# Spreading bias, mask and norm-weight rows over the partitions with VectorE's stream shuffle in place of one-row matmuls

## The chip, the cores and the metric

The kernel runs on the 8 cores of one Trainium2 chip. Each core computes 64 of the 512 tokens, reads all weights itself, and writes its own 64 x 1024 slice of the output. There is no traffic between the cores. The metric is the device time of the slowest core, in microseconds (us).

## The reference, cut to what matters

```python
h = rms_norm(x, pre_mix_g)
proj = h @ w_in                                   # q | k | v | u_pool | u_conv | gate logits
attn = moba_attention(q, k, v, rel_bias) @ w_attn_o        # own and past blocks, T5 bias
pool = pool_mixer(u_pool, w_pool_g, pool_scale) @ w_pool_o # trailing means, windows 2/4/8/16
conv = conv_module(u_conv, ...) @ w_conv_o        # GLU, causal depthwise conv 31, LayerNorm, swish
gates = sigmoid(g_logits + b_gate)                # three gates of 1024 channels each
merged = gates[0] * attn + gates[1] * pool + gates[2] * conv
x = x + rms_norm(merged @ w_out, post_mix_g)
h = rms_norm(x, pre_ffn_g)
x = x + rms_norm((silu(h @ W_gate) * (h @ W_up)) @ w_ffn_out, post_ffn_g)
```

D_MODEL is 1024, SEQ 512, D_FF 2816; everything is float32. With 512 tokens and blocks of 256, every past block is selected, so attention is causal attention with a bias that depends on the distance.

## The kernel before, in words

Each engine has one program written out by hand in order; semaphores join them, and no planner stands behind it.

**The weight stream.** SyncE's queue loads the transposed input `x_keys`, the key and value weights, and then the list `STREAM`: 61 chunks, of 1 MB mostly (768 KB in the third feed-forward unit, 512 KB for the last two, `down_end`). They go round a ring of 15 slots in SBUF. Chunk c waits until TensorE has counted `chunk_used` up to c - 14, so it is issued when the chunk 15 places before it has been used. TensorE's `chunk(c)` waits for the landing of chunk c. The order of `STREAM` is the order of the projections: q, conv, pool, gate_pool, gate_conv, gate_attn, branch (the three output projections), out, three feed-forward units (gate and up), down.

**TensorE.** First keys and values for all 512 tokens, each product as three matmuls of split operands (L697 to L713). Then `unit` and `near_unit` (L667 and L765 are their matmuls) take chunk by chunk the projections of the core's own tokens. A product of 64 tokens with 1024 columns is two matmuls of 512 columns, one into the lower and one into the upper 64 partitions of a PSUM bank (`halves`); a chunk of 1 MB is four such matmuls. Each float32 matmul shows as two records in the trace. Between the projections stand the transposes, the scores (L822), the transposes of the probabilities (L829), the pool product (L836), the mean and the variance of the convolution's LayerNorm as matmuls (L841, L848), attention times values (L856) and the spread of the LayerNorm's factor (L864).

**The rows.** Eleven vectors of 512 numbers have to stand on all partitions: six halves of the gate bias, two halves each of `post_mix_g` and `post_ffn_g`, and the mask of the padded keys. GpSimd loads them into `rows` (L322, on partitions 0, 32, 64 and 96) when the values' matmuls are done. TensorE spreads a row by a matmul with one input partition, a column of ones times the row. The mask goes into bank 7 (L804), where ScalarE (L405) and VectorE (L557) add it to the attention bias. `gate_unit` writes the gate bias into the bank first (`row_halves`, L780: two matmuls) and accumulates the projection on it. `post_mix_g` is spread behind the branch projections and copied out by ScalarE (L454), `post_ffn_g` behind the first sum of squares (L465).

**The stretch from the scores to the branches.** VectorE takes the maxima of the scores (L569), multiplies its half of the convolution's taps (`conv_taps`, L243, 64 x 31 products on each partition), scales the probabilities (L576, L577), sums the taps of both halves (L581) and adds `b_dw` (L584). GpSimd computes the pool's sums first (L326 to L336) and then the other half of the taps, for which it waits on all four scores, since its buffer lies over the keys. TensorE has behind the pool product a wait for `y_made` (the summed taps) ahead of the mean's matmuls, and only behind them the gate_conv projection. ScalarE takes the tanh of a gate straight from its bank (L425).

The two lines on TensorE around which the order changes are:

```python
pe.wait_ge(y_made, 2)                    # mean matmuls, L841, then
gate_unit("gate_conv", bank[2], R_GATE + 4)
```

## Time and profile before

| | us |
|---|---|
| median of 3 runs (221.44 to 222.16) | 221.62 |
| the profiled execution, device time | 219.48 |
| its span, slowest core (core 3) | 217.6 |
| spans of the 8 cores | 215.9 to 217.6 |
| TensorE busy, core 3 | 205.1 (94%) |
| VectorE busy | 58.8 (27%) |
| ScalarE busy | 46.7 (21%) |
| GpSimd busy | 28.1 (13%) |
| moved by DMA | 68.15 MB, 313 GB/s over the span |

The span goes from the first to the last instruction of a core. A busy TensorE is not one at its peak: the mean granted clock of core 3 is 0.874 of full speed, and matmuls overlap in the records. Busy shares are averages over stages; which wait ends last in a stage has to be read from the timeline and the chain of waits. DMA transfers are followed by their time from issue to landing.

### The profile page before, as it was taken

The numbers are of one execution on the slowest core, as the hardware profiler recorded it, in microseconds if no ns is written. First come the engines' busy times: TensorE is split into PE (matmuls) and PEld (weight loads), VectorE is DVE, ScalarE is ACT, GpSimd is POOL, SyncE is SP. The second block draws the span as 40 slices with busy tenths as digits, with TensorE's granted clock in tenths as the row PEclk, the third lists the DMA queues.
The fourth block names the chain that finished last, engine by engine and source line by source line (L and its number), as shares of the span: only waits on it lengthen the run. The fifth ranks groups of instructions, "written<-read, shape, count | busy, mean of one in ns | idle before, by whom it ended". The sixth has DMA issues, their size and how long they took to land.

```text
span 217.6 us, 2170 instructions; the slowest of 8 cores (215.9 to 217.6 us)
## 1 busy us (share of the span) xinstructions
PE 205.1 (94%) x863; PEld 100.5 (46%) x863; DVE 58.8 (27%) x112; ACT 46.7 (21%) x93; POOL 28.1 (13%) x43
## 2 busy tenths in 40 slices
PE   7799999999999997599999998999999999999991
PEld 7578888678635434226533232233233244333320
DVE  0479642570003599500101410401011011100003
ACT  3679243210604511401301021201001011100001
POOL 7000793100300570001000000101000000000001
PEclk9999999999999999679888888678888888888886
DMA  5999999999899999999999999999999999999701
GB/s 133 277 314 349 352 337 349 340 328 319 280 320 355 328 343 324 342 349 346 351 331 346 348 339 339 333 336 334 355 346 314 332 356 339 345 339 340 252 17 48
DMA packets 12870, 68.15 MB, mean 313 GB/s; under 512 B 1747, under 2 KB 2748, under 8 KB 6076
## 3 DMA queue, kind: packets, MB, share of 16 engines
q1 hardware_dynamic: 12224, 67.78, 92.6%
q0 software_dynamic: 256, 0.09, 0.4%
q10 hardware_dynamic: 380, 0.14, 0.3%
q8 instruction: 7, 0.11, 0.2%
q14 instruction: 3, 0.02, 0.1%
HBM read 67.74 MB, written 0.27 MB: 312 GB/s over the span
## 4 chain that ended last, share of the span: by engine, by line
PE 55%; issue 30%; DVE 9%; DMA 2%; POOL 1%; ACT 1%; POOLq 0%; DVEq 0%; SPq 0%
PE bank L667 22%; PE bank L765 5%; PE bank L707 4%; PE bank L710 4%; PE bank L713 3%; PE bank L697 3%; PE bank L698 3%; PE bank L699 3%; DVE taps L243 3%; DMA kv_raw<-in_w_k_dram 2%; PE bank L856 2%; DVE y_conv L581 2%; PE bank L822 2%; PE bank L780 1%; DVE prob L577 1%
## 5 line engine op out<-in xcount | busy, mean ns | idle before, releaser
L667 PE MATMUL bank<-ring,xT 128*64 128x512 f32 (+1 forms) x192 | 48.2, 672 | 0.2 <-DVE xT L635 0.2
L667 PEld LDWEIGHTS bank<-ring,xT 128*64 128x64 f32 x192 | 16.2, 160 | 29.8 <-issue 29.8
L667 PE MATMUL bank<-ring,h_own 128*64 128x512 f32 (+1 forms) x128 | 27.8, 592 | 0.0
L667 PE MATMUL bank<-ring,ffT 128*64 128x512 f32 x88 | 23.6, 701 | 0.0
L667 PEld LDWEIGHTS bank<-ring,h_own 128*64 128x64 f32 x128 | 9.5, 147 | 18.8 <-issue 17.8
L508 DVE TENSOR_TENSOR kv_lo<-kv_raw,kv_hi 128x512 fp32r<-128x512 f32 x16 | 13.3, 837 | 17.0 <-ACT kv_hi L368 16.8
L667 PEld LDWEIGHTS bank<-ring,ffT 128*64 128x64 f32 x88 | 7.0, 156 | 14.8 <-issue 14.8
L368 ACT ACTIVATE kv_hi<-kv_raw 128x512 fp32r<-128x512 f32 x16 | 10.0, 628 | 15.9 <-PE bank L699 6.8
L697 PE MATMUL bank<-kv_hi,x_hi 128*128 128x512 f32 x32 | 13.1, 409 | 0.0
L699 PE MATMUL bank<-kv_hi,x_lo 128*128 128x512 f32 x32 | 12.5, 390 | 0.0
L698 PE MATMUL bank<-kv_lo,x_hi 128*128 128x512 f32 x32 | 12.5, 390 | 0.0
L707 PE MATMUL bank<-x_hi,kv_hi 128*128 128x512 f32 x32 | 9.7, 428 | 1.3 <-ACT kv_hi L368 1.3
L765 PE MATMUL bank<-ring,h_own 128*96 128x512 f32 (+1 forms) x32 | 10.8, 490 | 0.0
L710 PE MATMUL bank<-x_hi,kv_lo 128*128 128x512 f32 x32 | 9.2, 412 | 0.0
L314 POOL TENSOR_TENSOR ss<-ss,sq 128x512 f32<-128x512 f32 x6 | 9.1, 1512 | 0.5
L473 ACT ACTIVATE ff_tanh<-bank,stat 128x512 f32<-128x512 f32 (+1 forms) x3 | 2.0, 652 | 32.0 <-PE bank L667 20.8
L351 POOL TENSOR_TENSOR stat<-stat 128x1 f32<-128x1 f32 x1 | 0.6, 568 | 63.6 <-DVE stat L619 63.6
L667 PE MATMUL bank<-ring,mixT 128*64 128x512 f32 x32 | 8.6, 702 | 0.0
L713 PE MATMUL bank<-x_lo,kv_hi 128*128 128x512 f32 x32 | 8.6, 390 | 0.0
L707 PEld LDWEIGHTS bank<-x_hi,kv_hi 128*128 128x128 f32 x32 | 6.3, 204 | 3.2 <-issue 2.0
L765 PEld LDWEIGHTS bank<-ring,h_own 128*96 128x96 f32 x32 | 5.1, 163 | 5.6 <-issue 4.9
L425 ACT ACTIVATE gate<-bank 128x512 f32<-128x512 f32 x3 | 1.8, 598 | 26.4 <-PE bank L667 26.4
(158 smaller groups left out, 202.8 us busy)
## 6 DMA issues: line engine op xcount, KB each, us to landing
ring<-in_down_dram SPq DMA_DIRECT2D x10, 1024.0 KB, 21.7
ring<-in_ff_gate_dram SPq DMA_DIRECT2D x8, 1024.0 KB, 15.2
ring<-in_ff_up_dram SPq DMA_DIRECT2D x8, 1024.0 KB, 14.5
ring<-in_gate_pool_dram SPq DMA_DIRECT2D x4, 1024.0 KB, 31.6
ring<-in_gate_conv_dram SPq DMA_DIRECT2D x4, 1024.0 KB, 30.7
ring<-in_gate_attn_dram SPq DMA_DIRECT2D x4, 1024.0 KB, 22.0
ring<-in_branch_dram SPq DMA_DIRECT2D x4, 1024.0 KB, 21.1
ring<-in_out_dram SPq DMA_DIRECT2D x4, 1024.0 KB, 18.2
```

The costliest lines, as they stand in the source:

```text
L243: return engine.tensor_tensor(taps[c][:, :, :], windows, w, ALU.mult)
L314: pool.tensor_tensor(ss[:, :], ss[:, :], sq[:, k, :], ALU.add).then_inc(sq_added, 1)
L368: act.activation(kv_hi[:, i % KV_STAGE, :], kv_raw[:, i, :], ACT.Copy).then_inc(w_hi_made, 1)
L508: dve.tensor_tensor(kv_lo[:, i, :], kv_raw[:, i, :], kv_hi[:, i % KV_STAGE, :].bitcast(F32), ALU.subtract)\
L667: ins = pe.matmul(dst[64 * h:64 * h + 64, 0:n], lhsT, w[:, h * n:(h + 1) * n], start=start, stop=stop)
L697: pe.matmul(dst, a_hi, b_hi, start=start, stop=False)
L698: pe.matmul(dst, a_hi, b_lo, start=False, stop=False)
L699: return pe.matmul(dst, a_lo, b_hi, start=False, stop=stop)
L707: pe.matmul(bank[p][:, :], w_hi[p], x_hi[:, k, :], start=k == 0, stop=False)
L710: pe.matmul(bank[p][:, :], kv_lo[:, k, p * P:(p + 1) * P], x_hi[:, k, :], start=False, stop=False)
L713: ins = pe.matmul(bank[p][:, :], w_hi[p], x_lo[:, k, 0:SEQ], start=False, stop=k == KT - 1)
L765: ins = pe.matmul(dst[0:NEAR_TOK, 0:n], near[k], w[:, i, :], start=k == 0, stop=k == KT - 1)
```

## The change

The one-row matmuls go. Three tensors replace `rows`: `pad` (the mask, four copies), `gate_rows` and `gain_rows`. GpSimd zeroes the target tile (`pad_mask`, `gate`, `gain_mix`, `gain_ffn`), then a DMA puts a row on partitions 0, 32, 64 and 96, and VectorE's `stream_shuffle` with the index list `[0] * 32` copies the first partition of each group of 32 to the other 31, in place. VectorE adds the projection in the bank to the spread bias (`gate_sum`), and ScalarE takes the tanh in SBUF.

The mask is loaded at the start of the kernel, the gate rows where `rows` was loaded, and the norm weights after the taps have been summed. GpSimd does its half of the taps ahead of the pool's sums and without the wait for the scores (its buffer lies elsewhere now). On TensorE the mean's matmuls move behind gate_conv, the variance's between the two halves of attention, and the spread of the LayerNorm's factor into the middle of gate_attn. The waits for `v_made` now stand at the scores, one for each pair, and the wait for `bias_made` goes. `gate_attn` is summed on VectorE ahead of the shuffles of the norm weights and of `convT`.

```diff
@@ gpsimd
             link(pool.memset(pool_w[:, :, :], 0.0))
+            link(pool.memset(pad_mask[:, :], 0.0))
+            for r in range(4):
+                pool.dma_start(pad_mask[32 * r:32 * r + 1, :], pad_in[r:r + 1]).then_inc(pad_full, 16)
...
             pool.wait_ge(kv_step, 2 * KT)
+            link(pool.memset(gate[:, :, :], 0.0))
             for r in range(4):
-                pool.dma_start(rows[32 * r:32 * r + 1, :, :], rows_in[r:r + 1]).then_inc(rows_full, 16)
+                pool.dma_start(gate[32 * r:32 * r + 1, :, :], gate_rows_in[r:r + 1]).then_inc(gate_rows_full, 16)
+
+            pool.wait_ge(conv_u_made, 1)
+            conv_taps(pool, 0).then_inc(taps_made, 1)
...
-            pool.wait_ge(conv_u_made, 1)
-            pool.wait_ge(score_full, PAIRS)
-            conv_taps(pool, 0).then_inc(taps_made, 1)
+            pool.wait_ge(taps_summed, 2)
+            for i, gain in enumerate((gain_mix, gain_ffn)):
+                link(pool.memset(gain[:, :], 0.0))
+                for r in range(4):
+                    pool.dma_start(gain[32 * r:32 * r + 1, :], gain_rows_in[r:r + 1, i]).then_inc(gain_rows_full, 16)
             pool.wait_ge(ms_conv_made, 1)
@@ scalar
-            gate_tanh("gate_pool", 1, 1)
             act.wait_ge(taps_summed, 1)
...
-            gate_tanh("gate_conv", 2, 2)
+            gate_tanh(1, 1)
+            gate_tanh(2, 2)
...
-            gate_tanh("gate_attn", 0, 3)
-
-            act.wait_ge(gain_full, 1)
-            act.activation(gain_mix[:, :], bank[5][:, :], ACT.Copy).then_inc(gain_spread, 1)
+            gate_tanh(3, 0)
@@ vector
+            def spread(t, full, n, made):
+
+                dve.wait_ge(full, n)
+                dve.stream_shuffle(t, t, [0] * 32).then_inc(made, 1)
+
+            spread(pad_mask[:, :], pad_full, 64, pad_spread)
+            for i in range(3):
+                spread(gate[:, i, :], gate_rows_full, 64, gate_spread)
+
             dve.wait_ge(q_bd_zeroed, 1)
...
+            def gate_sum(name, i, b):
+
+                dve.wait_ge(chunk_used, AFTER[name])
+                dve.tensor_tensor(gate[:, i, :], bank[b][:, :], gate[:, i, :], ALU.add).then_inc(gate_summed, 1)
+
+            dve.wait_ge(gate_spread, 3)
+            gate_sum("gate_pool", 1, 1)
+            gate_sum("gate_conv", 2, 2)
             dve.wait_ge(mean_full, 1)
...
+            gate_sum("gate_attn", 0, 3)
+            for i, gain in enumerate((gain_mix, gain_ffn)):
+                spread(gain[:, :], gain_rows_full, 128, gain_spread)
             dve.wait_ge(y_tanh_made, 1)
@@ tensor
-            pe.wait_ge(rows_full, 64)
-            pe.wait_ge(v_made, PAIRS)
-            one, values = row_of(R_PAD)
-            pe.matmul(bank[7][:, :], one, values, start=True, stop=True).then_inc(pad_full, 1)
...
-                if p == PAIRS - 1:
-                    pe.wait_ge(bias_made, 1)
+                pe.wait_ge(v_made, p + 1)
...
-            gate_unit("gate_pool", bank[1], R_GATE + 2)
+            unit("gate_pool", bank[1], HALF, own)
...
-            pe.wait_ge(y_made, 2)
-            pe.wait_ge(poolT_made, 2)
-            for c in range(2):
-                ins = pe.matmul(bank[0][:, 0:OWN], mean_w[:, :], y_conv[:, c, :], start=c == 0, stop=c == 1)
-            ins.then_inc(mean_full, 1)
             pe.wait_ge(u_pool_made, 1)
-            gate_unit("gate_conv", bank[2], R_GATE + 4)
+            unit("gate_conv", bank[2], HALF, own)
...
+            pe.wait_ge(y_made, 2)
+            pe.wait_ge(poolT_made, 2)
+            for c in range(2):
+                ins = pe.matmul(bank[0][:, 0:OWN], mean_w[:, :], y_conv[:, c, :], start=c == 0, stop=c == 1)
+            ins.then_inc(mean_full, 1)
             pe.wait_ge(probT_made, PAIRS)
             attention(ATTN_BANK[0], (0, 1))
+            pe.wait_ge(y_sq_made, 1)
...
             attention(ATTN_BANK[1], (2, 3))
...
-            gate_unit("gate_attn", bank[3], R_GATE)
+            c = FIRST["gate_attn"]
+            for k in range(KT):
...
+                if k == 4:
+                    pe.wait_ge(conv_diag_made, 1)
+                    pe.matmul(bank[0][:, 320:320 + OWN], ones[0:OWN, :], diag[0:OWN, 0, 0:OWN], start=True, stop=True)\
+                        .then_inc(conv_row_full, 1)
+                ins = halves(bank[3], HALF, own[k], w[:, k % 2, :], k == 0, k == KT - 1)
...
-            row_halves(bank[5], R_MIX, True).then_inc(gain_full, 1)
...
-            row_halves(bank[3], R_FFN, True).then_inc(gain_full, 1)
```

## Rows read from the trace of the kernel before

**Rows 1.** The page, core 3: 40 equal slices; DMA busy tenths; bandwidth.

```profile
DMA  5999999999899999999999999999999999999701
GB/s 133 277 314 349 352 337 349 340 328 319 280 320 355 328 343 324 342 349 346 351 331 346 348 339 339 333 336 334 355 346 314 332 356 339 345 339 340 252 17 48
```

**Rows 2.** Cores: first to last instruction, mean granted clock.

```profile
core 2: 217.4 us, clock 0.870
core 3: 217.6 us, clock 0.874
...
core 7: 215.9 us, clock 0.879
```

**Rows 3.** The page's DMA issues: count, KB each, median us to landing.

```profile
ring<-in_ff_gate_dram SPq DMA_DIRECT2D x8, 1024.0 KB, 15.2
```

**Rows 4.** Tile `ring`, core 3, 179 to 181 us: ns, first and last start.

```profile
L274 SPq DMA_DIRECT2D ring<-in_down_dram x1: 328/328/328, 179.9 to 179.9; - x1
...
DMA to landing us min/median/max: 26.7/26.7/26.7
```

**Rows 5.** Tile `ring`, core 2, 178.5 to 180.6 us: the same chunk.

```profile
L274 SPq DMA_DIRECT2D ring<-in_down_dram x1: 327/327/327, 179.7 to 179.7; - x1
...
DMA to landing us min/median/max: 28.1/28.1/28.1
```

**Rows 6.** Timeline, TensorE, core 3: start, us, records, [idle before <-releaser].

```profile
197.45 14.93 PE L667 MATMUL bank<-ring,ffT 128*64 128x512 f32 x56
```

**Rows 7.** Timeline, TensorE, core 2, the same stretch.

```profile
197.22 15.01 PE L667 MATMUL bank<-ring,ffT 128*64 128x512 f32 x56
```

**Rows 8.** Timeline, TensorE, core 7, from 200 us.

```profile
206.08 4.43 PE L667 MATMUL bank<-ring,ffT 128*64 128x512 f32 x16 [0.28 <-DMA ring<-in_down_dram]
```

**Rows 9.** Timeline, core 3, 56 to 92 us.

```profile
56.05 2.02 POOL L322 DMA_DIRECT2D rows<-in_rows_dram  x4 [14.54 <-PE bank L699]
...
66.55 1.12 PE L804 MATMUL bank<-rows,ones 1*128 1x512 f32 x2
...
75.54 1.07 PE L780 MATMUL bank<-rows,ones 1*64 1x512 f32 x4
...
76.06 4.08 POOL L243 TENSOR_TENSOR taps<-u_conv,vec 128x1984 f32<-128x1984 f32 x1
...
76.26 5.96 DVE L243 TENSOR_TENSOR taps<-u_conv,vec 128x1984 f32<-128x1984 f32 x1
...
76.54 7.09 PE L667 MATMUL bank<-ring,h_own 128*64 128x512 f32 x32
...
84.52 4.34 DVE L581 TENSOR_REDUCE y_conv<-taps 128x64 f32<-128x1984 f32 x2
...
89.38 1.10 PE L841 MATMUL bank<-y_conv,mean_w 128*128 128x64 f32 x4 [3.46 <-DVE y_conv L584]
90.41 1.97 PE L780 MATMUL bank<-rows,ones 1*64 1x512 f32 x4
```

**Rows 10.** Timeline, core 3, 92 to 126 us.

```profile
92.31 8.42 PE L667 MATMUL bank<-ring,h_own 128*64 128x512 f32 x32
...
105.71 1.28 PE L780 MATMUL bank<-rows,ones 1*64 1x512 f32 x4
...
117.76 0.69 DVE L606 SCALAR_TENSOR_TENSOR mix_a<-gate,bank 128x512 f32<-128x512 f32 x1 [10.17 <-PE bank L667]
...
123.88 1.27 PE L780 MATMUL bank<-rows,ones 1*64 1x512 f32 x4
```

**Rows 11.** Windows, core 3: us, engines busy (x), granted clock, DMA share, GB/s.

```profile
88.00:94.00 6.00, 4.62 (x12) 1.75 (x14) 1.85 (x5) 1.23 (x4) 0.00 (x0) 0.52 1.00 350
140.00:142.00 2.00, 2.00 (x8) 0.72 (x6) 0.00 (x0) 0.00 (x0) 0.00 (x0) 0.50 1.07 369
```

**Rows 12.** Windows, core 7, the same columns.

```profile
140.00:142.00 2.00, 2.00 (x10) 0.77 (x8) 0.00 (x0) 0.00 (x0) 0.00 (x0) 0.81 1.06 348
```

**Rows 13.** Tile `rows`, core 3: its four DMAs.

```profile
DMA to landing us min/median/max: 6.9/7.1/7.8
```

More of the change, by code:

```diff
@@ L769, in near_unit @@
                 return ins
-            def row_of(row):
-                at_ = 32 * (row % 4)
-                return ones[at_:at_ + 1, 0:P], rows[at_:at_ + 1, row // 4, :]
-            def row_halves(dst, row, stop):
-                for h in range(2):
-                    one, values = row_of(row + h)
-                    ins = pe.matmul(dst[64 * h:64 * h + 64, :], one[:, 0:64], values, start=True, stop=stop)
-                return ins
-            def gate_unit(name, dst, row):
-                row_halves(dst, row, False)
-                c, k = FIRST[name], 0
-                while k < KT:
-                    w = chunk(c)
-                    for i in range(w.shape[1]):
-                        ins = halves(dst, HALF, own[k], w[:, i, :], False, k == KT - 1)
-                        k += 1
-                    ins.then_inc(chunk_used, 1)
-                    c += 1
             unit("q", bank[3], 256, own)
@@ L837, in _ @@
                     .then_inc(pool_y_full, 1)
-            pe.wait_ge(y_made, 2)
-            pe.wait_ge(poolT_made, 2)
-            for c in range(2):
-                ins = pe.matmul(bank[0][:, 0:OWN], mean_w[:, :], y_conv[:, c, :], start=c == 0, stop=c == 1)
-            ins.then_inc(mean_full, 1)
-            pe.wait_ge(u_pool_made, 1)
-            gate_unit("gate_conv", bank[2], R_GATE + 4)
-            pe.wait_ge(y_sq_made, 1)
-            for c in range(2):
-                ins = pe.matmul(bank[0][0:OWN, 256:257], y_sq[:, c, :], mean_w[:, 0:1], start=c == 0, stop=c == 1)
-            ins.then_inc(var_full, 1)
+            pe.wait_ge(u_pool_made, 1)
+            unit("gate_conv", bank[2], HALF, own)
             def attention(b, pairs):
@@ L858, in attention @@
                 ins.then_inc(attn_full, 1)
+            pe.wait_ge(y_made, 2)
[3 more added lines that the diff above has]
+            ins.then_inc(mean_full, 1)
             pe.wait_ge(probT_made, PAIRS)
             attention(ATTN_BANK[0], (0, 1))
+            pe.wait_ge(y_sq_made, 1)
+            for c in range(2):
+                ins = pe.matmul(bank[0][0:OWN, 256:257], y_sq[:, c, :], mean_w[:, 0:1], start=c == 0, stop=c == 1)
+            ins.then_inc(var_full, 1)
             attention(ATTN_BANK[1], (2, 3))
-            pe.wait_ge(conv_diag_made, 1)
-            pe.matmul(bank[0][:, 320:320 + OWN], ones[0:OWN, :], diag[0:OWN, 0, 0:OWN], start=True, stop=True)\
-                .then_inc(conv_row_full, 1)
-            pe.wait_ge(q_bd_made, 2)
-            gate_unit("gate_attn", bank[3], R_GATE)
+            c = FIRST["gate_attn"]
+            for k in range(KT):
+                if k % 2 == 0:
+                    w = chunk(c + k // 2)
+                if k == 4:
[3 more added lines that the diff above has]
+                ins = halves(bank[3], HALF, own[k], w[:, k % 2, :], k == 0, k == KT - 1)
+                if k % 2:
+                    ins.then_inc(chunk_used, 1)
             b0 = FIRST["branch"]
@@ L1050 @@
         keys = padded[::-1][:SEQ]
-        pad_row = np.where(np.arange(SEQ) < end, 0.0, MASKED).astype(np.float32)[None]
+        pad_row = np.where(np.arange(SEQ) < end, 0.0, MASKED).astype(np.float32)
         own = {
             "x_keys": keys.T.reshape(KT, P, SEQ),
-            "rows": np.concatenate([gains, pad_row, np.zeros_like(pad_row)], axis=0).reshape(3, 4, 512).transpose(1, 0, 2),
+            "pad": np.stack([pad_row] * 4),
             "share": pool_shares(core),
```

46 lines of the change are left out of this document (22 added, 24 removed).

## The prediction

> **What bounds the kernel now.** I read the page's slices first, then the cores, the DMA landings at the end, and last the timeline of TensorE between the scores and the branches. The page calls TensorE 94% busy, which looks like the bound. The slices say something else: from the second to the 37th of 40 the DMA engines are 9 tenths busy or more at mostly 320 to 350 GB/s [rows 1]. Both streams are nearly full, so the question is which one ends last, and that is read at the last chunks.
>
> On core 3 the tenth `down` chunk is issued at 179.9 and lands 26.7 later, at 206.6 [rows 4]. The last stretch of TensorE is 7 chunks of work (56 records at 8 for a chunk) in 14.93 us, 2.1 us each, ending at 212.4 [rows 6]. The tenth chunk and the two halves behind it are the last two chunks' worth, so it was taken up at 212.4 - 4.2 - 0.2 (the last record's tail) = 208.0. It had lain there 1.4 us. On core 2 the same chunk landed at 179.7 + 28.1 = 207.8 [rows 5]; its stretch ends at 212.23 [rows 7], so it was taken up at 207.8: no slack at all. Core 7, whose TensorE came earlier, stands waiting for a `down` chunk at 206.08 [rows 8] and has the shortest span, 215.9 [rows 2]. So TensorE and the weight stream finish within 1.4 us of each other on core 3 and together on core 2. Further up there is much slack: a chunk of ff_gate lands 15.2 us after its issue [rows 3], but is used a whole ring of 15 chunks later, over 30 us. TensorE needs 2.1 us for a chunk, the stream about 3 us (1 MB at 345 GB/s), so the lead of the stream shrinks by nearly 1 us a chunk and is used up just at the end.
>
> From that follows the rule for this case: whatever TensorE wins in the middle is paid out only until it stands on the landings. Of a gain of many microseconds, core 3 keeps 1.4, core 2 nothing.
>
> **What the change does to TensorE, part by part (core 3).**
>
> The mask's one-row matmul goes: 1.12 [rows 9], 1.1 with its neighbours' overlap taken off. The gate bias' three pairs go: 1.07, 1.97 and 1.28 [rows 9, 10], together 4.3. The pairs for the norm weights (1.27 [rows 10]) stood where TensorE waits for VectorE's merge or its new x anyway; they give nothing.
>
> The mean moves behind gate_conv. Before, TensorE idled 3.46 us for the summed taps [rows 9], and its clock fell: 0.52 granted from 88 to 94 [rows 11], the lower of the two levels, 1.2 of 2.4 GHz. Gate_conv took 8.42 against 7.09 for the equal gate_pool at full clock [rows 9, 10], so 1.3 lost, and half of the mean's 1.10, 0.5. Is y_made in time in the new place? TensorE comes to the scores 1.1 earlier, VectorE starts its taps at 75.2 instead of 76.26. Now the taps' price: 5.96 on VectorE beside 4.08 on GpSimd for the same shape [rows 9]. GpSimd's end at 80.14, VectorE's at 82.22, 2.08 later; one number a cycle for 1984 numbers would be about that. I read it as VectorE standing still while GpSimd works, then needing 2.08. After the change GpSimd begins as soon as `u_conv` is there, before VectorE's four maxima, so at 72.4 at the latest (four times 0.69 [rows 10], the nearest row, before 75.2), and is done at 76.5 at the latest. VectorE's taps end between 77.3 and 78.6, 3.6 to 4.9 earlier. Add 2.3 for the probabilities (82.22 to 84.52, where the sums start), 4.34 for the sums and 0.5 for `b_dw` (from 88.86 to TensorE's start at 89.38): y_made at 85.7. TensorE has gate_pool from 74.4 to 81.4, transposes and pool product 2.3 (83.6 to 85.9 before), gate_conv to 90.7. So 5 us of cover. If GpSimd's pool sums, now behind its taps, hold VectorE up for as much as one more of its taps (4.08), cover remains. If all cover went, TensorE would idle as before and the 5.3 would not come.
>
> The Trainium skill has a rule for this stall (SBUF — State Buffer, "SBUF: two separate sides"): GpSimd and a VectorE instruction with two SBUF inputs take a shared pair of ports as an exclusive lock, and the one that comes second blocks for the whole of the other. The trace agrees with it: 5.96 is 3.88 of standing still and 2.08 of work [rows 9]. By a fair split of the ports instead, VectorE would save only some 2 us; y_made would be at 88, still ahead of 90.7.
>
> Sum: 1.1 + 4.3 + 3.5 + 1.3 + 0.5 = 10.7 us.
>
> **What it adds.** VectorE gets six shuffles and three sums of 128 x 512. The sums have one bank and one SBUF input like L606: 0.69 each [rows 10]. The trace shows no shuffle. From below, the taps' sums do 512 numbers in 0.56 (4.34 for twice 1984); from above, 2.2, as long as one sum of 1984, the longest single pass on VectorE. I take 0.69, a copy of the same size. The mask's shuffle lies in an idle stretch. The gate's three wait for rows that are zeroed and issued from 56.05: 2.02 for four issues and up to 7.8 to land [rows 9, 13], and before them the memset of 1536 numbers, between 0 and 3.2 (taps' pace on GpSimd), I take 1.5. They land at 66.9, the shuffles end at 69.0, and queued behind them on VectorE is the copy of q into its blocks, for which TensorE waits at the scores, at 71 (75.54 less four scores of 0.9, less 1.1). Under 1 us of copy: in time. With the memset at 3.2, the wait is 0.5; with shuffles of 2.2 it is 3.
>
> At the end of gate_attn VectorE has sum, two shuffles and `convT`, 4 x 0.69 = 2.8, while TensorE has the pool branch, 2.1: a new wait of 0 to 0.7, I take 0.5. With shuffles of 2.2 it is 3.7. The norm weights' eight DMAs are issued after 85 and land before 100, and the factor of the LayerNorm comes behind them on GpSimd without being late.
>
> Where the norm-weight matmuls stood, TensorE is now idle. After the merge and the new x it idles longer, and the clock can fall there: core 3 ran at 0.50 from 140 to 142, core 7 at 0.81 [rows 11, 12]. I count one fall more, 1.3 as at gate_conv. ScalarE loses two copies; nobody waits for that.
>
> Net: 10.7 - 0.5 - 1.3 = about 9 us earlier (from 10.7 down to 2 if every bound goes wrong at once).
>
> **What of it arrives.** TensorE 9 us earlier meets the stream in the last ten chunks and from there waits for each. The bytes are the same (the rows are tens of KB of 68 MB), and at no point is the stream starved now, so landings stay. Core 3 ends 1.4 earlier, at 216.2; core 2 stays at 217.4 and becomes the slowest: -0.2. Which core lands last, and when, differs from one execution to the next, while before, TensorE's pace kept even the well-supplied cores at 217: I take the largest of eight landings as somewhat below this one, between 217.4 and 215.9, say 216.7. Against the profiled execution's own 219.48 (span 217.6, 1.9 around it) that is 218.6. The median of the runs is 2.1 above the profiled one; I carry the difference over: 221.62 - 0.9 = 220.7. That 9 us on TensorE give 0.9 also means that an error of a few microseconds in any step above changes nothing.
>
> **Rivals.**
>
> *Half clock at the end (slower).* TensorE, now faster than its stream, is idle 0.9 of every 3 us over the last ten chunks. If its clock falls to half there and the last three landings come in such a phase, their 4.2 us become 4.2 x 0.81 / 0.5 = 6.8: +2.6, so core 2 at 220.0, core 3 at 218.8, time 222.8 to 224.0. It decides from the point where TensorE waits at all in the last 10 us. For it: the fall from 88 to 94 after 3.46 us idle [rows 9, 11]. Against it: that wait was one long one; core 7 waits in this stretch already and pays nothing [rows 2, 8].
> The Trainium skill describes it (TensorE: Matmul & The Clock Gate, "HAM oscillation — how this bites in real kernels"): waits for DMA slices throttle the clock again and again. By that rule the time would be the 222.8 to 224.0; no row here shows it at short waits.
>
> *The clock rises at the end.* With gaps in its work TensorE could be granted 1.0 instead of 0.81; the last 4.2 become 3.4: 219.9. For it only that the granted clock was higher in the first half.
>
> *The stream is no wall.* If the timed executions were late on TensorE and not on the landings, the gain passes through, up to 9: about 217. Against it core 7 [rows 8].
>
> *The order on VectorE fails.* Slow shuffles ahead of q and `convT`, each stall with a fall of the clock, use up all 10.7 and more: +1, 222.6. Against it: five separate covers must go.
>
> *The stream ends later*, through a different mix of small transfers: 0 to +1, 221.6 to 222.6.
>
> **Numbers.** Forecast 0.62, its own range 219.9 to 221.4. A measurement of this kernel tells 0.3% (0.66 us) from no change, so of it 0.40 is faster and 0.22 the same. Half clock 0.13, higher clock 0.08, no wall 0.05, VectorE's order 0.04, later stream 0.08 (0.05 same). Faster 0.40 + 0.08 + 0.05 = 0.53; same 0.27; slower 0.20. The range of 8 in 10 reaches from the higher clock's side, 219.2, to the mild end of half clock, 222.8.
>
> **What would show it.** After: no one-row matmuls; VectorE's taps near 2.1 and TensorE without a gap between pool product and gate_conv; gate_attn over 8 us earlier; TensorE waiting for `ring` in the `down` chunks on every core; last landings at 207 to 210 as before. Shuffles at 0.6 to 0.7. The forecast is wrong if the landings themselves move by over 1 us, if the clock reads 0.5 behind 190 us, or if TensorE still does not wait at the end.

## The result and the profile after

The changed kernel took 222.49 us, the kernel before in the same comparison 222.01 (medians of 20 runs each). The ratio is 1.0057, 95% interval 1.004 to 1.0075: slower by 0.57%, where 220.7 and "faster" had been forecast. (In some executions, of either kernel, the cores of one die run at a lower clock and longer; all ratios leave these out, and so does the median of e10 below.) Without its four longest runs, 224.4 to 230.5, the median of before is 221.53, 1.0 us below the changed kernel's. The profiled execution of the changed kernel took 222.4 us with a span of 220.5, right at its median.

The one of before that the prediction was built on, 219.48, was not: in the comparison none of the 20 runs of before was faster than 220.67. Whether that execution ran on the same chip is not on record. That is the first thing to carry through all that follows.

The page of the changed kernel (core 2, the slowest): engines, slices, queues and two groups with their idle time and what ended it.

```profile
span 220.5 us, 2157 instructions; the slowest of 8 cores (217.7 to 220.5 us)
PE 194.8 (88%) x841; PEld 93.5 (42%) x841; DVE 63.4 (29%) x127; ACT 45.8 (21%) x91; POOL 39.6 (18%) x59
...
PE   7999999999998999999887899997788777777691
...
PEclk9999999999999999999998688888888888888886
DMA  6999999999999999999999999999999999999701
GB/s 127 295 304 336 337 338 339 328 336 318 264 307 372 318 348 325 325 335 339 340 339 330 334 328 342 342 330 332 351 328 327 342 337 324 349 339 320 254 39 48
DMA packets 13254, 68.17 MB, mean 309 GB/s; under 512 B 2131, under 2 KB 3132, under 8 KB 6460
...
L689 PE MATMUL bank<-ring,xT 128*64 128x512 f32 (+1 forms) x192 | 50.6, 675 | 6.2 <-DMA ring<-in_ff_up_dram 4.9
...
L689 PE MATMUL bank<-ring,ffT 128*64 128x512 f32 x88 | 25.4, 709 | 7.8 <-DMA ring<-in_down_dram 7.7
```

The reader is to see three things. TensorE is no longer at 9 tenths in the second half, but at 7 and 8, and its idle time there is ended by landings of `ring`. The DMA row is as full as before [rows 1], the bytes are the same, the mean rate is 309 GB/s where before had 313. And the end is later although TensorE waits: what moved are the landings.

The middle of the kernel, core 3, timeline (start, us, engine, line, operation, records, idle before and its releaser):

```profile
65.67 0.73 DVE L554 STREAM_SHUFFLE gate<-gate 128x512 f32<-128x512 f32 x1
66.31 0.73 DVE L554 STREAM_SHUFFLE gate<-gate 128x512 f32<-128x512 f32 x1
...
67.56 0.88 DVE L565 COPY q_bd<-bank 64x256 f32<-64x256 f32 x2
...
70.15 4.10 POOL L240 TENSOR_TENSOR taps<-u_conv,vec 128x1984 f32<-128x1984 f32 x1 [12.06 <-DVE u_conv L574]
...
73.64 2.69 DVE L240 TENSOR_TENSOR taps<-u_conv,vec 128x1984 f32<-128x1984 f32 x1
74.22 2.47 POOL L330 TENSOR_TENSOR sum_a<-u_pool 128x190 f32<-128x190 f32 x1
...
81.74 0.56 PE L829 MATMUL bank<-d_pool,pool_w 128*128 128x64 f32 x4
82.23 7.09 PE L689 MATMUL bank<-ring,h_own 128*64 128x512 f32 x32
...
89.25 0.66 PE L847 MATMUL bank<-y_conv,mean_w 128*128 128x64 f32 x4
...
93.98 3.65 PE L689 MATMUL bank<-ring,h_own 128*64 128x512 f32 x16
```

Against [rows 9, 10]: no one-row matmul is left, no gap lies between the pool product and gate_conv, gate_conv takes 7.09 for 8.42, and VectorE's taps take 2.69 for 5.96. Gate_attn began at 106.92 before and begins at 93.98 now, 12.9 us earlier. So the change did to TensorE what it should.

The end, TensorE on core 2, which is to be laid beside [rows 7]:

```profile
201.21 2.33 PE L689 MATMUL bank<-ring,ffT 128*64 128x512 f32 x8 [0.68 <-DMA ring<-in_down_dram]
204.43 2.33 PE L689 MATMUL bank<-ring,ffT 128*64 128x512 f32 x8 [0.89 <-DMA ring<-in_down_dram]
208.15 2.33 PE L689 MATMUL bank<-ring,ffT 128*64 128x512 f32 x8 [1.40 <-DMA ring<-in_down_dram]
210.81 4.43 PE L689 MATMUL bank<-ring,ffT 128*64 128x512 f32 x16 [0.33 <-DMA ring<-in_down_dram]
```

Before, 56 records in one piece without a wait; now a wait ahead of every chunk. From 148 us on this core takes each chunk up 0.04 to 0.14 us after it landed, but for one at 162 and the two halves at the end (0.8 to 1.0). The last full chunk came at 210.8; the same chunk came at 207.8 before [rows 5], 3.0 us earlier, with the same bytes. Averaged over the cores the last transfer landed at 211.9 against 208.7.

All 13 us that TensorE gained are eaten at the stream, and the slowest core ends on a landing. The landing is not all of it, though. On core 5 the same chunk was taken up almost as late, and yet its span is 219.4 us against 220.5 of core 2:

```profile
210.59 3.65 PE L689 MATMUL bank<-ring,ffT 128*64 128x512 f32 x16 [0.69 <-DMA ring<-in_down_dram]
```

Core 5 was granted the full clock at the end (3.65 us for this work), core 2 0.81 of it (4.43). Of the 1.1 us between the two ends only 0.2 are the landing. Two questions are left about the landings: why were they 3 us later, and was it the change that moved them?

### The profile page after: what moved, and what is told of

Same layout as the page of the kernel before. It is cut to its first block, busy times and chain, and to the rows that moved or that the text cites. A ratio compares the mean times of both kernels' runs of the same rounds, so it can differ in the third digit from the quotient of the medians.

```text
span 220.5 us, 2157 instructions; the slowest of 8 cores (217.7 to 220.5 us)
## 1 busy us (share of the span) xinstructions
PE 194.8 (88%) x841; PEld 93.5 (42%) x841; DVE 63.4 (29%) x127; ACT 45.8 (21%) x91; POOL 39.6 (18%) x59
## 2 busy tenths in 40 slices
DMA packets 13254, 68.17 MB, mean 309 GB/s; under 512 B 2131, under 2 KB 3132, under 8 KB 6460
## 4 chain that ended last, share of the span: by engine, by line
issue 39%; PE 26%; DMA 19%; POOL 5%; DVE 3%; SPq 3%; ACT 3%; POOLq 0%; DVEq 0%
PE bank L689 20%; DMA bias<-near_bias 14%; DMA kv_raw<-in_w_k_dram 5%; POOL ss L314 4%; PE bank L840 2%; PE bank L815 2%; SPq L245 1%; SPq L246 1%; ACT bias L411 1%; PE bank L822 1%; PE bank L892 1%; ACT x_hi L382 1%; ACT kv_hi L374 1%; POOL ss L311 1%; DVE mix_a L636 0%
## 5 line engine op out<-in xcount | busy, mean ns | idle before, releaser
L689 PE MATMUL bank<-ring,xT 128*64 128x512 f32 (+1 forms) x192 | 50.6, 675 | 6.2 <-DMA ring<-in_ff_up_dram 4.9
L689 PE MATMUL bank<-ring,ffT 128*64 128x512 f32 x88 | 25.4, 709 | 7.8 <-DMA ring<-in_down_dram 7.7
L689 PEld LDWEIGHTS bank<-ring,xT 128*64 128x64 f32 x192 | 14.6, 157 | 39.9 <-issue 22.5
L689 PE MATMUL bank<-ring,h_own 128*64 128x512 f32 (+1 forms) x128 | 25.2, 543 | 0.0
L510 DVE TENSOR_TENSOR kv_lo<-kv_raw,kv_hi 128x512 fp32r<-128x512 f32 x16 | 15.3, 968 | 13.3 <-ACT kv_hi L374 13.2
L689 PEld LDWEIGHTS bank<-ring,ffT 128*64 128x64 f32 x88 | 6.3, 153 | 25.3 <-DMA ring<-in_down_dram 11.3
L689 PEld LDWEIGHTS bank<-ring,h_own 128*64 128x64 f32 x128 | 8.7, 137 | 13.8 <-issue 12.5
L787 PE MATMUL bank<-ring,h_own 128*96 128x512 f32 (+1 forms) x32 | 10.7, 488 | 0.0
L671 DVE SCALAR_TENSOR_TENSOR ff<-ff_silu,stat,bank 128x512 f32<-128x512 f32 (+1 forms) x3 | 2.1, 704 | 24.9 <-PE bank L689 24.9
L481 ACT ACTIVATE ffT<-bank 128x512 f32<-128x512 f32 (+1 forms) x3 | 1.7, 561 | 34.1 <-PE bank L925 34.1
L689 PE MATMUL bank<-ring,mixT 128*64 128x512 f32 x32 | 7.6, 633 | 0.0
```

The source lines that it names most:

```text
L510: dve.tensor_tensor(kv_lo[:, i, :], kv_raw[:, i, :], kv_hi[:, i % KV_STAGE, :].bitcast(F32), ALU.subtract)\
L689: ins = pe.matmul(dst[64 * h:64 * h + 64, 0:n], lhsT, w[:, h * n:(h + 1) * n], start=start, stop=stop)
L787: ins = pe.matmul(dst[0:NEAR_TOK, 0:n], near[k], w[:, i, :], start=k == 0, stop=k == KT - 1)
```

## The experiments

Times are medians in us; "ratio" is to the kernel before in the same job, with its 95% interval. Kernels of one job ran on the same chip: e1 to e4 and e5 to e8 on one, in two jobs, e9 to e12, e13 to e16 and e17 to e18 on three others. The chip of the first comparison is not on record. One theory (A) says that the landings set the time of the changed kernel and that they differ from one execution and one chip to the next by more than the effect looked for, so that the sign of the comparison is decided there. Against it stand: the change itself delays the stream (B), by its small row DMAs (C) or because SyncE, released earlier, queues more chunks ahead (D).

**The kernel before, once more** (e1, no edit).

> The kernel before, unchanged, with a second trace. The profiled executions are one each: before 217.6 us with its last chunk landed at 209.6 (core 3), after 220.5 with it landed at 213.2 (core 2). Theory A (the landings differ from one execution to the next, and the blind base was a lucky one): this trace lands its last chunk on some core at 211 to 213 and its slowest core there is stream-bound, TensorE waiting for ring chunks in the down stage; span 219 to 221. Theory B (the change itself makes the stream land 3 us later): the landings stay at 207.4 to 210.2 as in the first trace, span 217 to 218. Ratio to before 1.000 in both.

219.37, ratio 1.0016 (0.9988 to 1.0045). TensorE on the slowest core, 7:

```profile
201.05 1.94 PE L667 MATMUL bank<-ring,ffT 128*64 128x512 f32 x8 [1.42 <-DMA ring<-in_down_dram]
205.06 2.56 PE L667 MATMUL bank<-ring,ffT 128*64 128x512 f32 x8 [2.08 <-DMA ring<-in_down_dram]
208.02 4.45 PE L667 MATMUL bank<-ring,ffT 128*64 128x512 f32 x16 [0.39 <-DMA ring<-in_down_dram]
```

The kernel before, unchanged, waits for the stream at the end here, for up to 2.08 us. In the profiled execution of the prediction core 2 had no wait at all. Which of the two engines ends last is thus not a property of the kernel before, it changes with the execution. Its last transfers landed at 208.5 to 211.1 over the cores (mean 209.8, against 208.7). As a test of the two theories it is split: TensorE waits at the end, as A had it, but the span of 217.7 is the one that B named, and the landings lie between the two.

**2 MB less to load**, in before (e2) and in the changed kernel (e3): of each of the four ff1_gate chunks only the first half is loaded, so these columns are computed from stale data.

```diff
+                take = kk * width // 2 if name == "ff1_gate" else kk * width
-                sp.dma_start(ring[:, slot, 0:kk * width], stream[name][i])
+                sp.dma_start(ring[:, slot, 0:take], stream[name][i][:, 0:take])
```

> The kernel before with half of each of the four ff1_gate chunks not loaded (2 MB of the stream less on each core; those products use stale weights), TensorE's work unchanged. It measures how much of the time of before is the stream. If the timed executions of before are stream-bound on their slowest core: 1 to 3.5 us faster (2 MB are 6 us of stream, of which the part down to TensorE's own end is paid, 217.6 - 1.4 in the trace). If TensorE is the bound in most executions, as in the first trace on five of eight cores: under 0.5 us faster.

> The changed kernel with the same 2 MB less on each core (half of each ff1_gate chunk is not loaded). Its TensorE waits from 148 us on in the trace, so if the stream alone sets its end, it gains the whole 6 us (5.4 to 6.4), to about 216 to 217, and the 10 us that TensorE won in the middle become visible: clearly faster than the shortened kernel before. If something else than the stream holds the changed kernel, the gain is under 3 us.

Before: 217.05, ratio 0.9913 (0.988 to 0.9946), 1.9 us less. Changed: 216.27, ratio 0.9883 (0.9844 to 0.9922), 2.8 less than the changed kernel without row DMAs (219.07, below). The last landings fell by 2.1 between these two, from a mean of 209.5 to 207.4. The first expectation was met (1.9 within 1 to 3.5). The second missed: 2.8 is not 5.4 to 6.4, it even falls under the 3 us that were to speak against the stream, and the two shortened kernels are not clearly apart. But the halved chunks did not take half the time either. The windows say why (e3, core 7: TensorE, weight loads, VectorE, ScalarE, GpSimd busy; granted clock, DMA share, GB/s):

```profile
120.00:130.00 10.00, 7.56 (x32) 2.74 (x30) 2.59 (x7) 1.41 (x4) 0.55 (x1) 0.81 1.02 322
130.00:140.00 10.00, 10.00 (x40) 3.37 (x38) 0.16 (x1) 0.00 (x0) 0.78 (x3) 0.80 0.95 240
180.00:190.00 10.00, 6.65 (x29) 1.77 (x27) 0.00 (x0) 0.15 (x1) 0.00 (x0) 1.00 1.00 345
```

While the half rows pass, 4 KB of every 8, the queues are as busy and move 240 GB/s; one slice of the page shows 206. The stream saved 2 to 2.5 us, and the time followed in both kernels (in before 217.05 against e1's 219.37), though TensorE's work is the same as ever. Landings bound the end of both on this chip.

**The row DMAs taken out** (C; e4 and e14): mask and bias rows are zeros, norm weights ones, by a memset that releases the waits itself; no row is loaded.

```diff
-            link(pool.memset(gate[:, :, :], 0.0))
-            for r in range(4):
-                pool.dma_start(gate[32 * r:32 * r + 1, :, :], gate_rows_in[r:r + 1]).then_inc(gate_rows_full, 16)
+            pool.memset(gate[:, :, :], 0.0).then_inc(gate_rows_full, 64)
```

> The changed kernel without its 16 small row DMAs: mask and gate bias are set to 0 and the norm weights to 1 by GpSimd's memset, the shuffles and everything else as in the changed kernel. Theory C (the row DMAs, four at the start and eight at 84 us, cost the stream time): landings about 1 to 3 us earlier than with them, 0.5% to 1% faster than the changed kernel, so a ratio of 0.995 to 1.000 against before. Theory D (the stream lands later because TensorE frees its slots earlier and more transfers queue): no difference to the changed kernel, ratio 1.004 to 1.008. Theory A alone: no difference either.

219.07, ratio 1.0002 (0.9974 to 1.0029). Against the first comparison's 1.0057 this is what theory C had forecast (0.995 to 1.000), and not D or A (1.004 to 1.008). It lost that sense when the full change itself came to 0.9975 on this chip (e5, below). It was repeated beside the full change on a chip where the stream was slow:

> The changed kernel without its 16 small row DMAs (mask and gate bias 0, norm weights 1 by memset), now directly beside the changed kernel. Theory C: below it by 0.3% or more. Theory A: within 0.3% of it.

221.97, ratio 1.0002 (0.9972 to 1.0033), against 222.48 of the changed kernel there: 0.2% apart, inside what either interval allows.

**The same rows in 4 DMAs instead of 16** (e8 and e15), one for the mask, one for the biases, two for the norm weights:

```diff
-            for r in range(4):
-                pool.dma_start(pad_mask[32 * r:32 * r + 1, :], pad_in[r:r + 1]).then_inc(pad_full, 16)
+            pool.dma_start(pad_mask[0:P:32, :], pad_in).then_inc(pad_full, 16)
```

> The changed kernel with each group of four one-row DMAs replaced by a single DMA that writes partitions 0, 32, 64 and 96 (4 row DMAs in place of 16, the same bytes). If the number of GpSimd's DMAs is what costs the stream (theory C by issues), it comes down to the kernel without rows: ratio 0.998 to 1.002, landings earlier by 0.5 to 1 us than in the changed kernel. If the bytes or packets are what costs, or nothing does, the same as the changed kernel.

217.59, ratio 0.9957 (0.9922 to 0.9992), beside 218.33 of the changed kernel in its job: 0.7 us better, 0.2% by the two ratios, whose intervals overlap. The repeat did not confirm it:

> The changed kernel with its rows in 4 DMAs in place of 16, a second time, on this chip. Before: 0.9957 beside 0.9975 for the changed kernel, medians 217.59 and 218.33. If the number of GpSimd's DMAs costs: again 0.2% to 0.4% below the changed kernel; else equal to it.

222.29, ratio 1.0005 (0.9974 to 1.0036), beside 222.48.

**Dead rows added to before** (e6): four such DMAs at the start and eight behind the summed taps, into bytes that nothing reads.

> The kernel before with the small row DMAs of the changed kernel added as dead weight: four rows of 2 KB at the start (ahead of pool_w's loads, where the mask's are in the changed kernel) and eight behind the summed taps, all into a spare tile that nobody reads. TensorE's order and the one-row matmuls stay. Theory C: landings 0.5 to 2 us later, ratio 1.003 to 1.008 as for the change. Theory D (the stream slows because TensorE frees slots earlier) and A: 0.998 to 1.002.

Ratio 1.0014 (0.9975 to 1.0053). Of five runs around C three lie within 0.25% of what they are to be compared with (e6, e14, e15), e4 lies 0.3% above the full change on the same chip in another job, and the gain of e8 did not come back. The best value for C is 0 to 0.2%, not 0.57%; each interval leaves 0.3% open.

**SyncE held back** (D; e7 and e10): each chunk from the 16th on is issued six uses later, so nine chunks instead of 15 wait ahead.

```diff
-                    sp.wait_ge(chunk_used, c - SLOTS + 1)
+                    sp.wait_ge(chunk_used, min(c - SLOTS + 1 + HOLD, len(STREAM)))   # HOLD = 6
```

> The changed kernel with SyncE made to wait for six more used chunks before it issues the next (from chunk 15 on), so that at most nine chunks are issued ahead of TensorE instead of fifteen. The rest is as in the changed kernel. Theory D (many queued transfers slow the stream): landings earlier than in the changed kernel by 1 us or more and a ratio below it by 0.4% or more. Theories A and C: the same as the changed kernel within 0.3%, since TensorE waits on the landings and the queue never empties; if nine are too few, the DMA slices show holes and it is slower.

223.91, ratio 1.0238 (1.0185 to 1.0291). The page:

```profile
DMA  6999999999999089999999999999999999999921
GB/s 143 288 312 357 339 338 354 347 311 311 249 353 344 29 281 297 308 314 332 347 341 361 322 361 338 351 342 348 334 354 315 313 313 347 366 334 357 325 101 47
```

In the 14th slice the stream stands nearly still (29 GB/s), and that hole is never made good: the 17th chunk lands 3.8 us later than in the changed kernel of that job (means over the cores), the last one 5.3 later, the time is 5.6 longer. TensorE takes its first chunk of the ring only at 55 us, and with nine ahead instead of 15 the queue had run dry before the next were issued. Only the deep ring carries the stream over that pause. The run tests depth at the wrong place for D, so the hold was put on the second half alone (`HOLD if c >= 32 else 0`):

> The changed kernel with SyncE held to nine chunks ahead, from chunk 32 on only, where TensorE already waits or is about to wait for landings, so that no hole opens at 70 us as in the run that held from chunk 15. Theory D (a deep queue of transfers slows the stream): faster than the changed kernel of this job by 0.4% or more. Theory A: the same as it within 0.3%. The 2.4% of the earlier hold would then be the hole alone.

220.2, ratio 0.9975 (0.9926 to 1.0023); beside the changed kernel (220.02) nothing is gained. Traced last landings: mean 210.1 against 210.2. The ratio rests on four runs and the interval is wide, so D is not supported, but a few tenths of a per cent stay possible.

**TensorE's old order in the changed kernel** (e11): the mean stands ahead of gate_conv again, GpSimd's pool sums ahead of its taps.

> The changed kernel with the order put back: the mean's matmuls ahead of gate_conv, and on GpSimd the pool's sums ahead of its taps. Shuffles, row DMAs and sums on VectorE stay. Expected in the trace: VectorE's taps up from 2.7 us to 3 to 6, TensorE idle 2 to 4 us ahead of the mean, gate_attn begun 4 to 8 us later than in the changed kernel. Theory A: the time is that of the changed kernel within 0.3%, since the loss is within the stream's lead. If TensorE's gain in the middle does arrive in part, 0.3% to 1% slower than it.

220.19, ratio 0.9997 (0.996 to 1.0033), beside 220.02. Timeline, core 3:

```profile
72.72 4.09 POOL L240 TENSOR_TENSOR taps<-u_conv,vec 128x1984 f32<-128x1984 f32 x1
72.92 5.98 DVE L240 TENSOR_TENSOR taps<-u_conv,vec 128x1984 f32<-128x1984 f32 x1
...
86.24 1.12 PE L835 MATMUL bank<-y_conv,mean_w 128*128 128x64 f32 x4 [3.87 <-DVE y_conv L596]
...
87.29 9.76 PE L690 MATMUL bank<-ring,h_own 128*64 128x512 f32 x32
...
102.03 4.43 PE L690 MATMUL bank<-ring,h_own 128*64 128x512 f32 x16
```

The double price of the taps (5.98), the wait (3.87) and the half-clocked gate_conv (9.76) are all back, gate_attn begins at 102.03 for 95.01 in the changed kernel of this job (e9, core 3), 7.0 us later, and the time is the same within the intervals. This half of the change is worth 7 us to TensorE and no measurable part of them to the kernel.

**The changed kernel, four times more** (no edit), so that its place does not hang on one chip.

> The changed kernel, unchanged, beside the kernel before and the variants of this job, with a second trace. The changed kernel without its row DMAs stood at 1.0002 against before. Theory C (the row DMAs cost the stream): this one is again slower, 1.003 to 1.008, with landings of the last chunk 0.5 to 2 us later than before's. Theory A (the first result was mostly the draw of the landings, which have a wide spread): 0.999 to 1.003, last landings at 209 to 211.

> The changed kernel once more, beside the next three. First result 1.0057 (1.004 to 1.0075), second 0.9975 (0.9941 to 1.001), with equal work. Theory A (both kernels end on the stream; the sign of a half per cent is the draw of the landings on that chip and at that time): again within 0.4% of 1, either side. Theory C (the change itself costs the stream): 1.003 or more.

> The changed kernel beside the three below, so that it and its variants share one chip and one time. First result 1.0057, then 0.9975 and 0.9987. Theory A (the sign of half a per cent is the draw of the landings): within 0.4% of 1. Theory C (the row DMAs cost the stream): above 1.003.

> The changed kernel a fifth time, as the neighbour of the run above. So far 1.0057, 0.9975, 0.9987 and 1.0006. Theory A: within 0.4% of 1.

None of the four came to the 1.003 or more of theory C. The ranges of theory A held in e9 and e13 and were missed on the fast side in the other two: e5 was expected at 0.999 to 1.003 with landings at 209 to 211 and came to 0.9975 and 208.7, and e18 was expected within 0.4% of 1 and came out 0.69% faster, with an interval clear of 1.

The table sets them side by side, with the traced execution of each: when its slowest core took up the last full chunk, how long the work on the last chunks (16 records) took, and its time.

```
run                time     ratio (95%)               traced: chunk taken up, 16 records -> time
first comparison   222.49   1.0057 (1.004..1.0075)    210.8, 4.43 -> 222.40
e5_after_again     218.33   0.9975 (0.9941..1.001)    206.5, 3.65 -> 217.47
e9_after_third     220.02   0.9987 (0.9949..1.0025)   209.4, 3.65 -> 220.64
e13_after_fourth   222.48   1.0006 (0.9981..1.0031)   211.1, 4.43 -> 222.60
e18_after_fifth    218.03   0.9931 (0.9896..0.9965)   207.4, 3.65 -> 218.35
```

Rows behind the last column, TensorE: e5, then e9, then e13, then e18 (cores 2, 6, 4 and 1, each the slowest):

```profile
206.48 3.65 PE L689 MATMUL bank<-ring,ffT 128*64 128x512 f32 x16 [0.48 <-DMA ring<-in_down_dram]
```

```profile
209.40 3.65 PE L689 MATMUL bank<-ring,ffT 128*64 128x512 f32 x16 [0.42 <-DMA ring<-in_down_dram]
```

```profile
211.06 4.43 PE L689 MATMUL bank<-ring,ffT 128*64 128x512 f32 x16 [0.41 <-DMA ring<-in_down_dram]
```

```profile
207.43 3.65 PE L689 MATMUL bank<-ring,ffT 128*64 128x512 f32 x16 [1.07 <-DMA ring<-in_down_dram]
```

The time is the moment of that chunk plus 10.9 to 11.6; most of the 0.7 between is this row itself, 3.65 at a granted clock of 1.0 and 4.43 at 0.81. The same kernel, with the same bytes, takes its last full chunk up anywhere from 206.5 to 211.1. That explains the absolute times. It does not explain the ratios. Before is held up by its own TensorE at times, and not only where the stream is quick: a trace of it on the chip with the slowest stream exists (e16 below, in which only the head of the stream is changed, 222.24 us). On its slowest core, 4, TensorE went through the last seven chunks' worth without a wait, as in [rows 7], at a granted clock of 0.81, and the last full chunk had lain there 0.6 us (2.1 on core 0):

```profile
200.28 14.93 PE L673 MATMUL bank<-ring,ffT 128*64 128x512 f32 x56
```

What does go with the ratios is the granted clock, and no run separates it from the landings. The three traced executions with 3.65 belong to the ratios below 1, the two with 4.43 to those above. In the 20 runs of the first comparison the cores with a mean granted clock of about 0.90 (104 of 160) had spans of 219.6 us on average, those at 0.97 or more (54) 218.7. The mean over all cores was 0.93 there and 0.96 to 0.99 in the other four. The first comparison stays the odd one: on an equally slow stream e13 gave 1.0006, and the two intervals do not meet. The clocks of before in that comparison are not on record, and why before was 0.57% ahead in it stays open.

**A leaner head** (e12, e17 and e16), the one lever that the slices offer: the first slices move 127 to 304 GB/s. Row DMAs in fours as above, and `x` and `w_k` tiles 2 to 7 loaded in pairs, six DMAs of 512 KB in place of twelve.

```diff
-            for k in range(KT):
+            for k in range(2):
+            for k in range(2, KT, 2):
+                sp.dma_start(x_raw[:, k:k + 2, :], x_two[k // 2 - 1]).then_inc(x_full[k], 16)
+                sp.dma_start(kv_raw[:, k:k + 2, :], wk_two[k // 2 - 1]).then_inc(wk_full[k], 16)
```

> The changed kernel with its rows in four DMAs, as before, and in addition the head of the stream in larger packets: input and key weights for k = 2 to 7 come in pairs (rows of 4 KB instead of 2 KB, six DMAs of 512 KB instead of twelve of 256 KB). If the stream's first 20 us (277 and 314 GB/s in the second and third slice of the trace before, 340 later) are slow for the small packets, the last landing comes 0.5 to 1.5 us earlier and the time is 0.3% to 0.7% below that of the variant with four row DMAs (0.9957). If the later arrival of k = 2 to 7 holds up the keys' matmuls, nothing is lost at the end, since the stream has its lead.

218.91, ratio 0.9938 (0.9914 to 0.9963), beside 220.02 of the changed kernel: 0.5% below it, and 0.2% below the 0.9957 from another chip against which 0.3% to 0.7% had been expected. Windows from 5 to 10 us, core 6, the changed kernel (e9) and then the paired one:

```profile
5.00:10.00 5.00, 4.33 (x19) 2.77 (x18) 2.23 (x5) 2.79 (x6) 3.38 (x7) 1.00 0.88 236
```

```profile
5.00:10.00 5.00, 3.98 (x11) 2.98 (x10) 2.57 (x6) 3.11 (x6) 2.02 (x4) 1.00 0.98 276
```

236 GB/s become 276, and the mean last landing moves from 210.2 to 208.9. The repeat:

> The changed kernel with four row DMAs and the paired head of the stream, a second time. It stood at 0.9938 where the changed kernel stood at 0.9987. If the gain is the stream's shorter head, it is there again on any chip, 0.3% to 0.7% below the changed kernel beside it; if it was the draw, within 0.3% of it.

217.61, ratio 0.9898 (0.9856 to 0.994), beside 218.03; mean last landing 207.6 against 209.0. Twice below before with an interval clear of 1: on these two chips this version beats the kernel before. That it beats the changed kernel is likely but not shown, since the intervals overlap both times (0.9914 to 0.9963 against 0.9949 to 1.0025, and 0.9856 to 0.994 against 0.9896 to 0.9965). Nor is the head shown to be the cause. The first chunk of the ring, behind all of the head, landed at 29.9 for 30.3 (means over the cores) in the first pair of traces and at 29.8 for 29.6 in the second, so the head can account for 0.4 us at most of the 1.3 and 1.4 at the last landing. The head alone, in the kernel before, on the chip with the slow stream:

> The kernel before with only the head of the stream in pairs (input and key weights for k = 2 to 7 in six DMAs of 512 KB in place of twelve of 256 KB). The changed kernel with four row DMAs and the pairs was 0.9938. If the kernel before is bound by the stream on its slowest core in most executions: 0.996 to 1.000 (up to 1 us of stream, part of it lost where TensorE is late). If TensorE bounds it: 1.000.

Ratio 1.0009 (0.9973 to 1.0044): nothing, at the edge of what was expected. Whether the pairs need the change around them or a quicker chip is not separated, since the paired changed kernel did not run on that chip.

## Why the prediction missed

*Two nearly full streams that end together: right as a reading of that execution, wrong as a reading of the kernel.* The rows were read rightly [rows 4 to 8]; core 2 took its last full chunk up 0.04 us after it landed. But e1 shows the same kernel waiting at the end for 2 us.

*TensorE's gain in the middle: right, 12.9 for 10.7.* From the starts on core 3: gate_pool 3.6 earlier, where mask and first pair explain 2.2; the other 1.4 was there already when the conv chunks began (59.29 before, 57.90 after), ahead of any edit to TensorE's program, so 11.5 is what the edits to it gave. Between gate_pool and gate_conv 6.5 for 6.0, since the mean is gone from there altogether. From gate_conv to gate_attn 2.9 for 2.6.

*The taps: right.* 2.69 against 2.08 plus a rest of waiting of up to 1.3. That GpSimd's pool sums might then stand in VectorE's way was priced at up to one tap; it was the other way round, GpSimd's first sum took 2.47 for the 0.50 it takes alone. Nobody waited for it. Standing still is what the row shows on both sides (5.98 for 2.69 in e11, 2.47 for 0.50). The Trainium skill calls it an exclusive lock of a shared port pair (SBUF — State Buffer, "SBUF: two separate sides"); the trace agrees.

*Shuffles: right,* 0.73 each at a pitch of 0.63, for 0.69. The gate's rows landed at 65.6 for 66.9, the copy of q began at 67.56 for 69.0, and the scores did not wait. The wait for `convT` is 0.55 for 0.5. The "one fall more" of the clock, 1.3, was not one more. Where it was expected, behind the merge and the new x, the clock did fall on core 2 and stayed in full on core 5 after the same waits; but before had such a fall at the same place too [rows 11]. Core 2, two TensorE rows and then a window (columns as above):

```profile
120.07 0.42 PE L901 MATMUL bank<-stat,pair_sum 128*128 128x1 f32 x2 [0.79 <-ACT junk L464]
121.96 1.08 PE L892 MATMUL bank<-ident,x 128*128 128x128 f32 x4 [1.47 <-DVE x L653]
...
123.00:125.00 2.00, 1.99 (x7) 0.80 (x8) 0.42 (x1) 0.06 (x1) 0.00 (x0) 0.50 0.94 348
```

*Half clock at the end (rival): did not come.* TensorE was busy in 46.25 of 72 us with a wait at nearly every chunk, and the clock was granted in full (core 5, the same columns as above):

```profile
140.00:212.00 72.00, 46.25 (x213) 13.60 (x213) 2.61 (x4) 2.95 (x5) 0.00 (x0) 1.00 0.96 324
```

Cores 0 to 3 of the changed kernel stayed at 0.81 there, as before, with the same short waits; none fell to 0.5. The rule of the Trainium skill (TensorE: Matmul & The Clock Gate, "HAM oscillation — how this bites in real kernels") did not come into play at the end, where the waits were 0.3 to 1.4 us on core 2 with 2.33 us of matmuls between them. The half clock in e11 came behind a wait of 3.87, and the one on core 2 at 123 us behind 0.79 and 1.47 with 0.42 of work between.

*The clock rises at the end (rival, 0.08): came, on some cores.* Cores 4 to 7 of the first trace and the slowest cores of e5, e9 and e18 took 3.65 for 4.43, the 0.8 that the rival had priced. The slowest core of the first comparison did not have it. The forecast held it apart from the landings, and the measured times depend on both.

*What arrives: here it failed.* "Landings stay" was taken from one execution. The last ones came 3.2 us later on average (211.9 for 208.7), by more than the 1 us that the prediction itself had named as a sign of being wrong. The step has two terms, and both were off. The base: 219.48 stood for the landing-bound time of before, and the 2.1 to the median were carried over as if they were a constant; in truth that execution had early landings (third-last transfer 207.8 on its latest core, 2). That the median runs have later ones is likely, not shown: no run of before at 222 us in that comparison was traced. The nearest is e16, 222.24 us, whose third-last transfer landed at up to 210.3. The largest of eight landings was set "somewhat below this one", -0.9, where the chunk that counts landed 3.0 later in the traced changed kernel. With the five comparisons at hand the term is -0.13% to -0.69% in three, +0.06% in one and +0.57% in the first. That the forecast of -0.4% lies among them would have been luck on any of these chips, since the step took neither the spread of the landings nor the clock into the number. The working itself held the warning: the median of runs lay 2.1 above the profiled execution, more than double the effect predicted, and nothing in the argument said what filled it.

*The later stream (rival) is what the first comparison shows*, at +0.57%, or 1.0 us between the medians (222.49 and 221.53), the upper end of the forecast 0 to +1. Its cause as named there, the mix of small transfers, was not borne out: 384 more packets, and no time beyond the intervals to be found for them in e4, e6, e14 and e15. What moved the landings in its place is not shown, beyond that they move between chips and executions with no edit at all. *The stream is no wall* fell with e11 and e3. *The order on VectorE* did not fail anywhere.

## What to carry to other kernels

When one profile shows two resources that end together, look at several executions, and at every core, before giving a sign: compare the profiled time with the spread of the timed runs first, and if it lies outside, treat its landings as a draw and not as the kernel's. An engine's gain is paid only up to the next stream; here 7 us on TensorE were worth nothing that could be measured, and 2 MB less to load were worth 2 to 3. Read the granted clock of the slowest core beside its last landing, since here the clock was worth about as much as the effect that was forecast (0.8 to 0.9 us), and the landings more. Keep the ring deep wherever the consumer pauses: the hole in the stream of e7 was paid in full at the end.

## What was not expected of the hardware

- The same 68 MB landed last at 208.7 to 212.8 (mean over cores) in the five traces of the changed kernel, at 320 to 350 GB/s in some three quarters of the slices of each. The Trainium skill has the per-core limit at about 358 GB/s (DMA: Bandwidth & Descriptors, "Specifications"). The means of the 34 slices between head and end, 331 to 339, lie below it; one or two slices of each trace, at 360 to 385, lie above.
- Rows of 4 KB cut out of 8 KB ran at 206 GB/s in one slice and 240 in the window above, with the queues fully busy, where whole rows ran at 322 to 345.
- The DMA of one row is split into many packets: 12 more such DMAs brought 384 more packets under 512 B (1747 to 2131). No run shows a cost.
- GpSimd can be the one that stands still: 0.50 became 2.47 beside VectorE's taps.
- Of the eight cores of one execution of the changed kernel, four were granted the full clock at the end and four 0.81, with the same work. The last chunks cost 3.65 on the former and 4.43 on the latter.
